# Front half of a streaming-encoder block: another order of K, V and transposes, and four staging buffers for the input weights

## The chip, the cores and the metric

The kernel runs on all eight cores of one Trainium2 chip. Each core works through the whole sequence of one of four batch elements, and owns half of its queries: two cores share a batch element. The cores don't talk to each other. The time is that of the slowest core, in microseconds on the device; a profile is one execution, recorded on the slowest core (here core 2).

## The reference

```python
def reference(x, ...):                       # x: (4, 8192, 1024) float32
    h = rms_norm(x, norm_mix_g)
    z = h @ w_in                             # 1024 -> 2568 columns: u, v (512 each), q, k, v_b (512 each), 8 forget logits
    u_a, v_a = gelu(z[u]), gelu(z[v])
    out_a = spatial_gating(u_a, v_a, ...)    # u * (W_s LN(v) + b), in blocks of 128 positions, 8 heads
    out_b = forgetting_attention(q, k, v_b, f_logit)   # softmax(q k^T / 8 + c[t] - c[s]) v, s <= t
    x = x + concat([out_a, out_b]) @ w_out
    x = x + conv_ffn(rms_norm(x, ...), ...)  # 1024 -> 2 * 2816, causal conv of width 3, SiLU gate, 2816 -> 1024
    return rms_norm(x, norm_final_g)
```

## The kernel before, in words

The kernel has a front half and a back half. The front half computes, for all 16 segments of 512 positions, the norm, its transposition and the input projection, and stores k, v, q and the gated heads in DRAM; it also converts w_out, w_up and w_down to bf16 there ("background", 37 pieces). All five engines then meet in a barrier (the semaphore s_adone), and a short phase for halo positions and the long phase of attention and feed-forward follow. The change touches the front half only.

Segments alternate. Even ones are *context* segments: the core needs only k, v and the forget logits of them. Odd ones are *own* segments, of which it computes everything. Work on PE goes in chunks of one PSUM bank; `front_chunks(p)` (line 45) lists those of segment p in order, and PE, ACT and DVE all walk this list, each taking its part. A chunk of the kinds K and Q is 8 matmuls with features as the output partitions (`feat`, L1248), one of V, VA, U and VT is 8 with positions there (`tok`, L1243), F is 32 small ones for the logits, T is 8 transposes of a tile of the *next* segment's normalised x (HBA) into a PSUM bank of two more (L1228), M are the spatial-gating matmuls (L1311), A transposes the gated result of the own segment before (L1267). Six banks form a ring for the chunks (`begin`, `N_ABANK`): a chunk waits until the one six places earlier in the ring was emptied. K, Q, VA, VT and U banks are emptied by ACT (copies L666 and L671, gelu L644, L649 and L654), V banks by DVE into VSTG (L919), the F bank and the M banks by DVE. The two banks of T and A are emptied by ACT (`tr_copy`, L601).

The order is written out by hand. In an own segment it is VA, U, V, F, then K and T alternated, Q, M; in a context segment V, F, VT, then K and T alternated, A.

DVE in segment p first turns the sums of squares of segment p+1 into a norm (`front_rs`, L823 and `rsqrt`, 12 small steps), makes the four tiles HBA of segment p+1 (`front_hb`, L830), in own segments each behind the statistics of one VA tile (`ln_stats`, L872 on), and then follows the list: V fills, F, layer norms of VA (at F) or of VAT (at VT), the gating at M (L945, L950). ACT squares segment p+2 (`front_sq`, L580) when it has done all chunks of segment p; the loads of x for segment p+2 (`load_xa`, L370) stand at the head of segment p in SP's queue. ACT also converts the background pieces (L597), one after each chunk named in BG_OWN or BG_CTX. SP's queue issues everything in program order, so a store that waits for a chunk holds up all behind it.

The opening: SP loads x of segment 0, g1, two pieces of w_in (1 MB each, eight by 128 rows of 256 columns), and then 16 constants, four of them into the buffer of segment 1's x (XA[1]); it waits for DVE's `s_constdone` (L365) before the other eight pieces and x of segment 1, since pieces have two staging buffers (WST) and the constants sit in XA[1]. DVE does all constants' conversions (L842 to L856) before the first norm, and PE waits for s_constdone too. ACT and DVE convert the ten pieces in turns (L587, L836), the last six before segment 0's chunks.

## Time and profile before

| | us |
|---|---|
| median of 3 runs (lowest, highest) | 3027.6 (3026.74, 3029.09) |
| profiled execution | 3033.89 |
| its span, first to last instruction, core 2 | 3032.4 |
| spans of the eight cores | 3012.0 to 3032.4 |
| their mean granted TensorE clock | 0.923 (core 2) to 0.937 |
| PE, DVE, ACT, POOL busy | 2487.8, 1945.0, 1809.0, 528.1 |
| front half, until its last matmul | about 709 |

The profiled execution is one more execution beside the three timed ones, and 6 us above their median. Busy times are averages over phases with different limits: POOL, for instance, does nothing at all in the front half. A row of a timeline has the start, the duration, the engine, the line, what is written from what, and in brackets how long the engine was idle before and what released it.

### The profile page before, as it was taken

To read this page: it belongs to the slowest core of one execution; us is meant where nothing else is said; L and a number is where in the kernel's file an instruction comes from. 1 tells how busy PE (TensorE), PEld (TensorE's weight loads), DVE (VectorE), ACT (ScalarE), POOL (GpSimd) and SP (SyncE) were. 2 spreads that over 40 slices of the span, in tenths; PEclk is the share of its full clock that TensorE was granted. 3 is DMA by queue.
4 is the path that set the end of the run, shared out by engine and by line. 5 is a ranking of instruction groups with operands and counts; after the bars stand their busy time and mean duration, and the time that the engine had idled before them with its cause. 6 is when DMAs were issued, how large, how long until landed. Compare 5 with 4: busy or idle time off the path is not lost.

```text
span 3032.4 us, 66082 instructions; the slowest of 8 cores (3012.0 to 3032.4 us)
## 1 busy us (share of the span) xinstructions
PE 2487.8 (82%) x20968; PEld 1134.3 (37%) x21326; DVE 1945.0 (64%) x3452; ACT 1809.0 (60%) x2350; POOL 528.1 (17%) x644
## 2 busy tenths in 40 slices
PE   2588899883587779889989988898889889888866
PEld 1244444442443334333433433343334334333322
DVE  2566666662247773796399359837963993697585
ACT  2455555541366667776777777777777777775221
POOL 0000000000112222232223222222322332232010
PEclk9799977995779999999999999999999999999899
DMA  7677776636523322443153225323431532342220
GB/s 210 180 214 201 202 202 197 196 121 212 208 75 99 123 76 78 121 139 106 45 173 111 85 82 159 94 75 124 139 104 52 172 104 85 96 140 95 66 91 28
DMA packets 233837, 384.93 MB, mean 127 GB/s; under 512 B 18704, under 2 KB 181008, under 8 KB 230304
## 3 DMA queue, kind: packets, MB, share of 16 engines
q1 hardware_dynamic: 233504, 380.69, 40.8%
q8 instruction: 185, 3.03, 0.4%
q14 instruction: 148, 1.21, 0.1%
HBM read 319.15 MB, written 61.47 MB: 126 GB/s over the span
## 4 chain that ended last, share of the span: by engine, by line
PE 41%; DVE 32%; issue 15%; ACT 5%; DMA 3%; SPq 2%; DVEq 2%; ACTq 0%; POOL 0%; PEldq 0%; POOLq 0%
PE PS L1510 10%; DVE Y L1131 8%; DVE Y L1127 8%; PE PS L1417 6%; PE PS L1397 6%; PE PS L1248 6%; PE PS L1458 4%; PE PS L1243 4%; DVE Y L1081 4%; PE PS L1500 3%; DVE VP L1028 2%; DVE ACTT L1084 2%; ACT AG L764 2%; ACT PT L788 1%; DMA WST<-w_in 1%
## 5 line engine op out<-in xcount | busy, mean ns | idle before, releaser
L788 ACT ACTIVATE PT<-PS 128x1024 bf16<-128x1024 f32 (+3 forms) x1152 | 1112.9, 995 | 307.7 <-PE PS L1397 255.1
L1500 PE MATMUL PS<-HT,WR 128*128 128x512 bf16 x2633 | 731.4, 394 | 165.5 <-ACT AG L764 107.1
L1187 POOL TENSOR_TENSOR VP<-VR,WG 128x520 bf16<-128x520 bf16 x288 | 382.1, 1327 | 1410.2 <-ACT WG L701 805.6
L1397 PE MATMUL PS<-QR,KR 64*128 64x512 bf16 (+2 forms) x2304 | 452.1, 388 | 64.9 <-ACT PT L788 52.7
L1417 PE MATMUL PS<-VP,PT 128*128 128x65 bf16 x8832 | 485.3, 197 | 11.3 <-DVE OB L1046 10.3
L1417 PEld LDWEIGHTS PS<-VP,PT 128*128 128x128 bf16 x8832 | 351.9, 99 | 256.6 <-issue 254.3
L764 ACT COPY AG<-PS 128x512 f32<-128x512 f32 x352 | 206.7, 593 | 340.3 <-DVE Y L1081 319.7
L1500 PEld LDWEIGHTS PS<-HT,WR 128*128 128x128 bf16 x2816 | 233.6, 100 | 376.2 <-issue 233.7
L1510 PE MATMUL PS<-WD,ACTT 128*128 128x512 bf16 x1330 | 335.8, 378 | 8.8 <-DVE ACTT L1084 4.8
L1205 POOL COPY AG<-AHALO 128x2 f32<-128x2 f32 x352 | 155.2, 456 | 1039.0 <-DVE Y L1081 745.7
L1028 DVE TENSOR_TENSOR VP<-VR,WG 128x520 bf16<-128x520 bf16 x288 | 207.6, 721 | 180.1 <-PE PS L1417 167.3
L1127 DVE TENSOR_SCALAR Y<-AG,WC,BC 128x512 f32<-128x512 f32 x352 | 284.0, 807 | 52.2 <-ACT AG L764 43.7
L1397 PEld LDWEIGHTS PS<-QR,KR 64*128 64x128 bf16 x2304 | 114.2, 93 | 519.3 <-issue 513.8
L1131 DVE SCALAR_TENSOR_TENSOR Y<-AG,WC,Y 128x512 f32<-128x512 f32 x352 | 274.8, 781 | 37.4 <-DVE Y L1127 0.9
L1134 DVE SCALAR_TENSOR_TENSOR Y<-AG,WC,Y 128x512 f32<-128x512 f32 x352 | 271.0, 770 | 37.1 <-DVE Y L1131 0.5
L1248 PE MATMUL PS<-HTA,WIN 128*128 128x512 bf16 x744 | 206.6, 433 | 91.2 <-DVE VSTG L919 89.5
L1075 DVE TENSOR_TENSOR X<-X,PS 128x512 f32<-128x512 f32 (+1 forms) x130 | 89.3, 687 | 298.9 <-PE PS L1510 186.5
L1243 PE MATMUL PS<-WIN,HTA 128*128 128x512 bf16 (+1 forms) x1568 | 265.0, 323 | 5.1 <-ACT HTA L601 2.9
L1243 PEld LDWEIGHTS PS<-WIN,HTA 128*128 128x128 bf16 x1600 | 123.6, 100 | 143.8 <-issue 51.1
L1510 PEld LDWEIGHTS PS<-WD,ACTT 128*128 128x128 bf16 x1408 | 118.2, 97 | 105.9 <-issue 7.4
L1248 PEld LDWEIGHTS PS<-HTA,WIN 128*128 128x128 bf16 x768 | 79.2, 108 | 189.6 <-issue 144.4
L666 ACT CAST KSTG<-PS 128x512 bf16<-128x512 f32 x64 | 37.9, 593 | 181.5 <-PE PS L1248 181.5
(155 smaller groups left out, 2015.5 us busy)
## 6 DMA issues: line engine op xcount, KB each, us to landing
WR<-wusc SPq DMA_DIRECT2D x176, 512.0 KB, 3.8
VR<-vsc SPq DMA_DIRECT2D x288, 130.0 KB, 2.5
KR<-ksc SPq DMA_DIRECT2D x288, 128.0 KB, 2.3
XA<-x SPq DMA_DIRECT2D x15, 2048.0 KB, 13.6
WST<-w_up SPq DMA_DIRECT2D x44, 512.0 KB, 7.4
WR<-wosc SPq DMA_DIRECT2D x16, 1024.0 KB, 5.2
X<-x SPq DMA_DIRECT2D x8, 2048.0 KB, 9.3
out<-X SPq DMA_DIRECT2D x32, 512.0 KB, 5.2
```

The costliest lines, as they stand in the source:

```text
L788: a.activation(out=PT[s % NPT][:, :, d * 128:512], in_=sc[:, :, d * 128:512], func=AF.Exp).then_inc(s_exp, 1)
L1028: v.tensor_tensor(out=VP[0][n % NPR][:, :].rearrange("p (b c) -> p b c", b=8), in0=VR[n % NVR][:, :].rearrange("p (b c) -> p b c", b=8), i ...
L1127: v.tensor_scalar(out=Y[u % 4][:, :], in0=AG[u % 4][:, 2:514], scalar1=WC[:, cj, 2:3], scalar2=BC[:, cj:cj + 1], op0=ALU.mult, op1=ALU.add ...
L1131: v.scalar_tensor_tensor(out=Y[u % 4][:, :], in0=AG[u % 4][:, 1:513], scalar=WC[:, cj, 1:2], in1=Y[u % 4][:, :], op0=ALU.mult, op1=ALU.add ...
L1134: v.scalar_tensor_tensor(out=Y[u % 4][:, :], in0=AG[u % 4][:, 0:512], scalar=WC[:, cj, 0:1], in1=Y[u % 4][:, :], op0=ALU.mult, op1=ALU.add ...
L1187: p.tensor_tensor(out=VP[1][n % NPR][:, :].rearrange("p (b c) -> p b c", b=8), in0=VR[n % NVR][:, :].rearrange("p (b c) -> p b c", b=8), i ...
L1243: i = pe.matmul(b[:, 0:w], lhsT=ht[:, k, t * 128:(t + 1) * 128], rhs=WIN[:, k, c0:c0 + w], start=(k == 0), stop=(k == 7))
L1248: i = pe.matmul(b, lhsT=WIN[:, k, c0:c0 + 128], rhs=ht[:, k, :], start=(k == 0), stop=(k == 7))
L1397: r = pe.matmul(PSUM[:, o + d * 128:o + 512], lhsT=KR[n % NKR][kr, (kb % 4) * 128:(kb % 4 + 1) * 128], rhs=QR[m % NQR][kr, d * 128:512], s ...
L1417: r = pe.matmul(PSUM[:, o:o + 65], lhsT=PT[s % NPT][:, e, q * 128:(q + 1) * 128], rhs=VP[q // 2][n % NPR][:, (kb % 4) * VW + 65 * e:(kb % ...
L1500: r = pe.matmul(b, lhsT=WR[:, q % 4, k * 256 + y * 128:k * 256 + (y + 1) * 128], rhs=HT[:, k, :], start=(k == 0), stop=(k == 7))
L1510: r = pe.matmul(b, lhsT=ACTT[:, k, x * 128:(x + 1) * 128], rhs=WD[:, k, y * 512:(y + 1) * 512], start=(k == 0), stop=(k == NCH - 1))
```

## The change

In a context segment the order becomes K0 to K3, then V and T alternated, F, VT, A; own segments keep theirs. The squares of segment p+2 are no longer made at the end of segment p but on ACT after U3 (own) or T2 (context). SP stores K ahead of V in context segments.

In the opening, pieces of w_in have four staging buffers, WST[0], WST[1] and the tiles U and VA, which are free until segment 1. The identity and g1 are loaded by ACT's DMA queue under a semaphore of their own, and PE waits for the identity alone. SP loads four pieces, the logits' weights and x of segment 1, then the 15 other constants, of which cm, sgwT and maskh go through VNT and QSTG instead of XA[1], then the other pieces. DVE scales g1, makes the norm and HBA of segment 0 and its two pieces first, and does the other constants behind. Pieces 4 to 9 are converted by POOL (GpSimd) instead of ACT and DVE. Q's first copy, M's first matmul and POOL's later work wait for s_constdone.

```diff
+SQ_OWN, SQ_CTX = ("U", 3), ("T", 2)
...
-    out += [("V", t) for t in range(4)] + [("F", 0)]
-    if not own:
-        out.append(("VT", 0))
-    for t in range(4):
-        out.append(("K", t))
-        if not last:
-            out.append(("T", t))
     if own:
+        out += [("V", t) for t in range(4)] + [("F", 0)]
+        for t in range(4):
+            out += [("K", t)] if last else [("K", t), ("T", t)]
         out += [("Q", t) for t in range(4)] + [("M", t) for t in range(4)]
-    elif p:
-        out += [("A", t) for t in range(4)]
+    else:
+        out += [("K", t) for t in range(4)]
+        for t in range(4):
+            out += [("V", t), ("T", t)]
+        out += [("F", 0), ("VT", 0)]
+        if p:
+            out += [("A", t) for t in range(4)]
...
+        WSG = [WST[0][:, :], WST[1][:, :], U[:].rearrange("p a c -> p (a c)"), VA[:].rearrange("p a c -> p (a c)")]
+        VNTF = VNT[:].rearrange("p a c -> p (a c)").bitcast(F32)
+        EYEF, CMF, SGWF = VNTF[:, 0:128], VNTF[:, 128:256], VNTF[:, 256:1280]
+        MASKF = QSTG[:].rearrange("p a c -> p (a c)").bitcast(F32)
...
             def load_win(n):
-                s = WIN_SLOTS[n]
-                if n >= 2:
-                    sp.wait_ge(s_cv[n % 2], n // 2)
...
+                s, b = WIN_SLOTS[n], n % 4
+                if n >= 4:
+                    sp.wait_ge(s_cv[b], n // 4)
...
-            sp.dma_start(out=G1[:], in_=pc("g1")).then_inc(s_const, 16)
-            load_win(0)
-            load_win(1)
-            for t, n in [(XA0[:, 0:128], "eye"), ... (FLAG[:], "flag")]:
-                sp.dma_start(out=t, in_=pc(n)).then_inc(s_const, 16)
-            sp.dma_start(out=WFS[:], ...).then_inc(s_wf, 16)
-            sp.wait_ge(s_constdone, 1)
-            load_win(2)
-            load_win(3)
+            for n in range(4):
+                load_win(n)
+            sp.dma_start(out=WFS[:], ...).then_inc(s_wf, 16)
             load_xa(1)
+            for t, n in [(FB[:], "fb"), (LNG[:], "lng"), (CMF, "cm"), (SGWF, "sgwT"), (MASKF, "maskh"),
+                         ... (FLAG[:], "flag")]:
+                sp.dma_start(out=t, in_=pc(n)).then_inc(s_const, 16)
             for n in range(4, 10):
                 load_win(n)
...
                 if own:
                     background()
                     background()
-                ring_copied(p, "V", 3)
-                sp.dma_start(out=vsc...)
-                background()
-                ring_copied(p, "K", 3)
-                sp.dma_start(out=ksc...)
-                if own:
+                    store_v()
+                    background()
+                    store_k()
                     background()
...
+                else:
+                    background()
+                    store_k()
+                    store_v()
...
+            a.dma_start(out=EYEF, in_=par_d[:, PC["eye"][0]:PC["eye"][1]]).then_inc(s_eye, 16)
+            a.dma_start(out=G1[:], in_=par_d[:, PC["g1"][0]:PC["g1"][1]]).then_inc(s_eye, 16)
             front_sq(0)
             convert_win(1)
             convert_win(3)
...
                 if p == 0:
-                    for n in (5, 7, 9):
-                        convert_win(n)
                     front_sq(1)
                 for z, (kind, t) in enumerate(front_chunks(p)):
+                    if z and p + 2 < 16 and front_chunks(p)[z - 1] == (SQ_OWN if own else SQ_CTX):
+                        front_sq(p + 2)
                     if z and p and front_chunks(p)[z - 1] in (BG_OWN if own else BG_CTX) and g < NBG:
                         convert_bg(g)
...
-                if p + 2 < 16:
-                    front_sq(p + 2)
...
+            v.wait_ge(s_eye, 32)
+            v.tensor_copy(out=ident[:], in_=EYEF).then_inc(s_ident, 1)
+            step(v.tensor_scalar(out=G1[:], in0=G1[:], scalar1=32.0, scalar2=None, op0=ALU.mult))
             front_rs(0)
             front_hb(0, 0)
             convert_win(0)
             for t in range(1, 4):
                 front_hb(0, t)
+            convert_win(2)
             v.wait_ge(s_wf, 16)
             v.tensor_copy(out=WIN[:, :, 2560:2568], in_=WFS[:]).then_inc(s_wfc, 1)
-            convert_win(2)
+            v.wait_ge(s_const, 16 * NCONST)
...
+            v.sem_inc(s_constdone, 1)
...
-                    for n in (4, 6, 8):
-                        convert_win(n)
...
+            for n in range(4, 10):
+                s, b = WIN_SLOTS[n], n % 4
+                p.wait_ge(s_wst[b], 16 * (n // 4 + 1))
+                p.tensor_copy(out=WIN[:, :, s * 256:(s + 1) * 256], in_=WSG[b].rearrange("p (k c) -> p k c", k=8)).then_inc(s_cv[b], 1)
             p.wait_ge(s_constdone, 1)
...
-            pe.wait_ge(s_constdone, 1)
+            pe.wait_ge(s_ident, 1)
...
                     elif kind == "VA":
+                        if p == 1 and t == 0:
+                            win_ready(0, 1)
...
                     elif kind == "U":
-                        if p == 1 and t == 0:
-                            win_ready(0, 1)
...
                     elif kind == "M":
+                        if p == 1 and t == 0:
+                            pe.wait_ge(s_constdone, 1)
```

## Rows read from the trace of the kernel before

**Rows 1.** The page: engines' busy time, and granted clock in 40 slices

```profile
PE 2487.8 (82%) x20968; PEld 1134.3 (37%) x21326; DVE 1945.0 (64%) x3452; ACT 1809.0 (60%) x2350; POOL 528.1 (17%) x644
...
PEclk9799977995779999999999999999999999999899
```

**Rows 2.** Stretches: length, busy PE, PEld, DVE, ACT, POOL, then PEclk, DMA share, GB/s

```profile
2.75:27.50 24.75, 0.00 (x0) 0.00 (x0) 0.00 (x0) 7.77 (x10) 0.00 (x0) 1.00 0.97 290
51.00:85.40 34.40, 13.94 (x86) 6.77 (x88) 3.68 (x3) 9.53 (x8) 0.00 (x0) 0.86 0.93 265
...
389.00:465.00 76.00, 69.40 (x398) 33.18 (x404) 49.33 (x125) 39.25 (x54) 0.00 (x0) 0.78 0.71 198
```

**Rows 3.** Timeline (start, duration in us, engine, line, tiles, count, [idle before]) up to segment 1

```profile
30.49 0.69 DVE L842 TENSOR_SCALAR G<-G 128x1024 f32<-128x1024 f32 x1 [27.96 <-DMA FLAG<-par]
...
39.02 1.28 DVE L830 SCALAR_TENSOR_TENSOR HBA<-XA,ST,G 128x1024 bf16<-128x1024 f32 x1
...
60.45 12.12 PE L1243 MATMUL PS<-WIN,HTA 128*128 128x512 bf16 x70 [1.54 <-ACT HTA L601]
...
114.08 21.66 PE L1243 MATMUL PS<-WIN,HTA 128*128 128x512 bf16 x126 [1.40 <-ACT HTA L601]
...
141.92 3.57 PE L1248 MATMUL PS<-HTA,WIN 128*128 128x512 bf16 x8 [3.99 <-DVE VSTG L919]
```

**Rows 4.** Timeline of PE: segments 4 and 5, and a short wait before

```profile
216.99 1.89 PE L1248 MATMUL PS<-HTA,WIN 128*128 128x512 bf16 x8 [2.95 <-DVE VSTG L919]
...
231.56 9.38 PE L1243 MATMUL PS<-WIN,HTA 128*128 128x512 bf16 x70
247.31 3.57 PE L1248 MATMUL PS<-HTA,WIN 128*128 128x512 bf16 x8 [6.37 <-DVE VSTG L919]
...
262.29 21.66 PE L1243 MATMUL PS<-WIN,HTA 128*128 128x512 bf16 x126
...
290.84 3.57 PE L1248 MATMUL PS<-HTA,WIN 128*128 128x512 bf16 x8 [4.70 <-DVE VSTG L919]
...
305.95 1.10 PE L1311 MATMUL PS<-VN,WMT 128*128 128x64 bf16 x32
```

**Rows 5.** Timeline of DVE in the same pair

```profile
237.31 0.69 DVE L950 TENSOR_TENSOR OA<-SQ,U 128x512 bf16<-128x512 f32 x1 [0.17 <-DVE SQ L945]
...
241.69 4.87 DVE L830 SCALAR_TENSOR_TENSOR HBA<-XA,ST,G 128x1024 bf16<-128x1024 f32 x4 [0.18 <-DVE ST L815]
...
256.64 0.69 DVE L888 TENSOR_TENSOR VNT<-VAT,LNG 128x512 bf16<-128x512 f32 x1
...
271.30 0.69 DVE L872 TENSOR_REDUCE LNS<-VA 128x8 f32<-128x512 f32 x1 [0.17 <-DVE ST L815]
...
290.01 2.48 DVE L919 CAST VSTG<-PS 128x512 bf16<-128x512 f32 x4
```

**Rows 6.** Issue of an XA load (SPq); ACT's squares, next gelu, transposes' copies; landing of XA loads

```profile
233.64 0.84 SPq L370 DMA_DIRECT2D XA<-x  x1
...
263.02 1.06 ACT L580 ACTIVATE DUMP<-XA 128x1024 bf16<-128x1024 f32 x1
...
267.80 1.55 ACT L644 ACTIVATE VA<-PS 128x512 f32<-128x512 f32 x3
...
L601 ACT COPY HTA<-PS 128x1024 bf16<-128x1024 bf16 x64 | 65.6, 1026 | 2.0 <-PE PS L1228 2.0
...
DMA to landing us min/median/max: 10.7/13.3/14.4
```

**Rows 7.** POOL and DVE side by side at 922 to 929 us, and POOL's multiplies

```profile
922.01 0.55 DVE L1127 TENSOR_SCALAR Y<-AG,WC,BC 128x512 f32<-128x512 f32 x1 [0.42 <-ACT AG L764]
...
926.72 1.48 POOL L1187 TENSOR_TENSOR VP<-VR,WG 128x520 bf16<-128x520 bf16 x1
...
927.20 1.28 DVE L1127 TENSOR_SCALAR Y<-AG,WC,BC 128x512 f32<-128x512 f32 x1
...
L1187 POOL TENSOR_TENSOR VP<-VR,WG x288: 1046/1477/2077, 805.1 to 2765.7; 128x520 bf16<-128x520 bf16 x144
```

100 lines of the change are left out of this document (47 added, 53 removed).

## The prediction

> **What bounds the kernel now.** I read the page first: PE is busy 82% of the span, but its granted clock has its low slices near the start (9, 7, 9, 9, 9, 7, 7, 9, 9, 5, 7, 7 tenths in the first twelve), and from about 900 us on it stays at 8 or 9 tenths [rows 1]. The change touches only the front half (to about 710 us), which ends in a barrier of all engines, so whatever the front saves comes off the end one for one. I then read the opening by the timeline. DVE waits 28 us for the last constant, scales constants and computes the first norm until 39.02, PE starts projecting at 60.45, segment 1 starts on PE at 114.08 and its second K chunk, which starts after a wait for DVE's fills of VSTG, at 141.92 [rows 3]. The stretch view shows the DMA engines busy 97% of the time at 290 GB/s in the first load and 93% at 265 GB/s while the last weights come [rows 2]; between them they stand still, because the weights behind two buffers wait for the constants' use.
>
> Then the steady state, one pair of segments: context segment 4 begins on PE at 231.56, own segment 5 at 262.29, and the next context segment at 305.95 + 1.1 = 307.1, so a pair takes 75.5 us. Of these PE idles 6.4 us before the first K of the context segment and 4.7 us before the second K of the own one, both times for VSTG, and the first eight matmuls after each take 3.57 us where eight take 1.89 us after an idle of 2.95 us [rows 4]. What fills VSTG is DVE, and its chain is what I add up: the own segment's gating ends at 237.31 + 0.69 = 238.0, norm statistics until 241.69 (3.7, of which about 0.2 is the wait; I use 3.5), four HBA 4.8, four V fills with F 2.7, the layer norm of VAT to 256.64 + 0.69 = 257.3 (8.2 us), a pause for the squares, the next norm statistics up to 271.30, and 18.7 us of layer norm and HBA until the V fills at 290.01 [rows 5]. The pause is there because ACT squares x only at the end of the context segment, 263.02 to 267.80, and DVE can't start its norm before [rows 6].
>
> **Steady pairs (2/3 to 12/13, six of them).** I set the start of a context segment on PE to 0. A chunk of eight matmuls is 1.75 us ((21.66 − 9.38)/7, seven chunks more in one row than in the other [rows 4]); a set of transposes comes to about 0.45 us by what is left of the 15.1 us between 290.84 and 305.95 when seven chunks and the slow start are taken out (an estimate).
> - K first: their banks are emptied by ACT, not by DVE, so K0 to K3 run 0 to 7.0 and V0 to 8.8. The wait of 6.4 us for VSTG goes. What is late next is HBA: DVE ends gating at 6.4, as before, and hb0 lands at 10.1 + 1.3 = 11.4. PE waits 2.7 us there, an idle after which the row at 216.99 still shows full speed. T0 ends at 12.0, then V1, T1, V2, T2, V3, T3 to 18.6, F and VT to 21.
> - Squares after T2 on ACT: T2's copy ends near 17.5 (1.03 us each), the four squares take 4.8 to 5.0 us, to 22.5, and behind them in ACT's queue wait T3's copy (to 23.5), VT's gelu (to 24.1) and the four copies of A. PE can't begin the own segment without T3's copy, and A2 and A3 wait for A0's and A1's: the own segment begins at about 26, against 30.7 before. Cover: the data. The XA load is issued at +2.1 and lands 13.3 us later, at +15.4 (12.8 to 16.5 by minimum and maximum), so just ahead of 17.5 [rows 6].
> - DVE from there: VT's layer norm can't start before the gelu at 24.1, so 24.1 + 8.2 + 3.5 + 18.7 + 0.7 (one fill) = 55.2 for the own segment's K1. PE would be ready at 26.1 + (290.84 − 4.7 − 262.3) = 50. PE's wait there doesn't go, it is 5.3 us where it was 4.7; I add 0.7 us for a colder start. The own segment ends 16.3 us after K1, as before: 55.3 + 16.3 + 0.7 = 72.3. A pair saves 75.5 − 72.3 = 3.2, six save **19 us**.
> - Squares in the own segment move from the end to after U3. They were off the path (DVE goes from gating, 238.0, to hb at 241.69 without a pause for them [rows 5]) and stay off it: ACT has nothing to do until K0's copy, so even a load that lands 2 us late is hidden; the background weight conversion behind them moves by 5 us and with it a load that is needed 15 us later. Without that cover it would cost its lateness. I take 0.
> - SP's new order: K's store ahead of V's, both landing long before the next reuse of KSTG (+49) or VSTG (+55). 0.
>
> **The last pair (14/15).** No squares are left, so T3's copy ends at 19.6 and A3 at 23.4: **7 us** saved on 30.7. Nothing of DVE binds there, as no HBA is made in segment 15.
>
> **The start.** Bytes by the code: x0 2.10 MB, eye and g1 0.59, four weight pieces 4.19, x1 2.10, constants 2.64, six weight pieces 6.29, x2 2.10. From 2.75 us at 290 GB/s the first three are in by 26.5, by 265 GB/s by 28.7 [rows 2]. ACT converts piece 3, copies four transposes, and PE starts near 35 instead of 60.45. Constants are in at about 45 (43 at 290, 47 at 265), the weights' last piece at 69, x2 at 76.5. SP's waits for conversions don't stop this stream as long as POOL takes under some 8 us a piece. DVE waits for the constants at 45 although segment 1's norm stands behind them in its queue: 39.02 − 30.49 = 8.5 us of constants and norm less what was taken ahead (one scaling, the identity), then four HBA 4.9, so 58. PE has done K and V0 and waits there, with no loss to the end, since ACT's squares of x2 stand ahead of T3's copy and x2 lands at 76.5. Squares 4.9, copy 1.0: segment 1 starts at 82.5 instead of 114.08, if nothing holds DVE.
> - POOL's six conversions are new, and no row has one. Bounds: 2048 elements at the fastest POOL multiply (1.046 us for 520) are 4.1 us, at 1.48 us they are 5.8 us; a copy that costs as little as ACT's or DVE's would be 2. I take 4.5, nearest to the uncontended row. Six take POOL from 49 to about 76. This itself is hidden behind x2.
> - They hold DVE up. The row at 927.20 shows DVE's tensor_scalar at 1.28 us, begun while a POOL instruction ran (926.72 to 928.20), and ending 0.28 after it; the one at 922.01, with no POOL beside it, takes 0.55 [rows 7]. If DVE only gets gaps between conversions from 49 on, its remaining 9 us (norm and HBA of segment 1) end between 82 and 88, T2's copy is late, the squares behind it too, and segment 1 starts at about 91.5. If DVE is not held at all it is 82.5. I take the middle, 87: gaps exist because a piece lands every 4 us and a conversion is about as long.
> - The Trainium skill, "SBUF — State Buffer", section "Who interferes with whom", says that a DVE instruction with two SBUF inputs or in a two-port mode and a GpSimd instruction lock each other out for a whole instruction. By that rule the 91.5 would hold, by no contention the 82.5; the row at 927.20 speaks for the rule.
>
> From segment 1's start, T3's copy, gelu and DVE's chain lead to K1: 87 + 0.6 + 8.2 + 3.5 + 18.7 + 0.7 = 118.7 instead of 141.92: **23 us** saved (19 to 28).
>
> **Sum.** 23 + 19 + 7 = 49. The profiled execution took 3033.9 us with a span of 3032.4; the median of the runs is 3027.6. Against the span: 2983. Against the median: 3027.6 − 49 = 2979.
>
> **Rivals.**
> 1. The squares find x late in context segments (or whatever else lies in ACT's way), by some 3 us. For: the load lands only 2 us ahead, and in a busier DMA stretch not even that. Against: the median. Each microsecond goes through T3's copy and VT's gelu into DVE's chain and K1, so a pair saves nothing: 23 + 0 + 7 = 30, 2998.
> 2. DVE is locked out fully at the start: 19 + 19 + 7 = 45 or, with POOL at 5.8 us, a few less: 2985.
> 3. PE becomes the bound in the pairs: its own work is 21.7 + 9.4 + 16 chunks and transposes, about 60 us, and a pair would save up to 12. For: all waits for VSTG were blamed on the order. Against: DVE's chain in a pair adds up to 60 too and crosses PE's twice. 23 + 6 × 10 + 7 = 90, 2938.
> 4. Slower than before: a PE with fewer gaps is granted less clock. On this core the stretch 389 to 465 already ran at 0.78 with PE busy 69 of 76 us [rows 2], against 0.9 or more later [rows 1]. Inside the front that costs 2 us a pair. But if it carries on in the later phases, which PE bounds, each 100 us at 0.78 instead of 0.95 cost some 18 us, and 49 us are gone after 270 us of it. Against: the later phases' density isn't changed. 3040.
> 5. The change doesn't do what it says, since the stream of weights, not the constants, sets segment 1's start: x2 lands only at 90. The start saves 11, total 37, 2991.
>
> **Numbers.** Forecast 0.50 (own range 2970 to 2988), rival 1 0.17, rival 2 0.12, rival 3 0.05, rival 4 0.05, rival 5 0.08, no change to speak of 0.03. About 0.2% (6 us) is what a measurement of this kernel tells from no change. Range: from half way to rival 3, 2958, to just above rival 1, 3002. Faster 0.92, within 0.2% 0.03, slower 0.05.
>
> **What would show it.** Right: segment 1's first tok matmul at 83 to 92 us, its second K at 114 to 123; context segments that take 26 us on PE with a wait of about 3 us before T0 for HBA; a wait of about 5 us before the own segment's second K for VSTG, unchanged; pairs of 72 us; DVE's tensor_tensor and scalar instructions between 49 and 76 us longer than their usual durations; ACT's VT gelu right behind the squares. Wrong: ACT idle for XA's load ahead of the squares in context segments (rival 1); no wait before the own K1 (rival 3); the granted clock under 0.9 after 900 us (rival 4); DMA idle between 28 and 76 us, or POOL's conversions longer than 6 us, which would move segment 1's start.

## The result: 2986.3 us, and the profile after

The changed kernel takes 2986.29 us (median of 4 runs, 2984.48 to 2987.82) where the kernel before takes 3027.17 beside it: the ratio is 0.9865 [0.985, 0.9879], a gain of 41 us. The forecast was 2979 with a range of 2958 to 3002. (Executions in which one half of the cores ran at a lower clock are left out, here and below.) The profiled execution of the changed kernel took 2985.78 us, and its slowest core, core 6, has a span of 2984.2.

The page of the changed kernel, for the lines that answer to [rows 1]:

```profile
PE 2501.7 (84%) x21326; PEld 1130.8 (38%) x21326; DVE 1948.0 (65%) x3449; ACT 1806.0 (61%) x2347; POOL 539.9 (18%) x650
...
PEclk8899999975889999999999999999999999999999
```

The work is the same, in a shorter span. After the first third the granted clock is at 9 tenths everywhere, so nothing of rival 4 (a lower clock in the later phases) shows.

Which stage gained is told by marks in PE's timeline, taken on all eight cores of the profiled execution of each kernel: the start of the M products that close segment 1, those that close segments 3, 5, ... 13 and 15 (neighbouring marks are one pair apart), and the end of the last matmul of the front half. Means over the cores, in us:

```
                         before   after   forecast    measured
M products of segment 1   157.7   128.4    -23         -29.3
a pair (six of them)       74.8    72.8     -3.2 each   -2.0 each (-12.0)
last pair                  66.8    61.3     -7          -5.5
end of the front half     702.1   655.3    -49         -46.8
rest of the span         2319.3  2321.9      0          +2.6
```

The start gained more than forecast, the pairs less. The table compares one execution of each kernel, with a gain of 44.2 us in the mean span (3021.5 to 2977.2), where the medians say 41. These 3 us are not lost to the slowest core: it lies 11 us above the mean in the profiled execution before (3032.4) and 7 in the one after (2984.2). The profiled execution of the kernel before was a long one, 3033.89 against a median of 3027.17, and that of the changed kernel has the lowest mean span of its four executions, 2977.2 against 2978.4 to 2980.1.

The opening, in the timeline of the changed kernel (core 6), to be read beside [rows 3]:

```profile
34.62 8.95 PE L1257 MATMUL PS<-HTA,WIN 128*128 128x512 bf16 x32 [1.44 <-ACT HTA L611]
46.63 0.48 DVE L864 MEMSET VNT<- 64x512 f32 x1 [15.91 <-DMA FLAG<-par]
53.45 0.17 DVE L825 TENSOR_TENSOR ST<-ST 128x4 f32<-128x4 f32 x1
...
54.09 1.89 POOL L1184 CAST WIN<-WST 128x2048 bf16<-128x2048 f32 x1 [2.50 <-DMA WST<-w_in]
54.26 1.74 DVE L825 TENSOR_TENSOR ST<-ST 128x4 f32<-128x4 f32 x1
57.52 6.59 DVE L840 SCALAR_TENSOR_TENSOR HBA<-XA,ST,G 128x1024 bf16<-128x1024 f32 x4 [0.18 <-DVE ST L827]
58.75 1.89 POOL L1184 CAST WIN<-U 128x2048 bf16<-128x2048 f32 x1 [2.76 <-DMA U<-w_in]
58.95 1.01 PE L1237 MATMUL PS<-ident,HBA 128*128 128x128 bf16 x8 [13.66 <-DVE HBA L840]
71.09 1.89 POOL L1184 CAST WIN<-WST 128x2048 bf16<-128x2048 f32 x1 [2.68 <-DMA WST<-w_in]
77.09 1.06 ACT L590 ACTIVATE DUMP<-XA 128x1024 bf16<-128x1024 f32 x1 [10.43 <-DMA XA<-x]
83.32 23.09 PE L1252 MATMUL PS<-WIN,HTA 128*128 128x512 bf16 x128 [13.07 <-ACT HTA L611]
```

Read it from the end. PE starts segment 1 at 83.32 instead of 114.08, after waiting 13.07 us for a copy of HTA. That copy stands behind the squares, whose first waited 10.43 us for XA from DMA and ran at 77.09. So x2's landing sets the start of segment 1 in this kernel. Core 6 is the latest of the eight here: in the mean of the cores the squares of x2 begin at 75.6 and segment 1 at 81.8 (before: 114.4). Above that lies what the forecast feared: POOL's conversions take 1.89 us (four of the six; the others 1.96 and 2.33), and POOL waits 0.65 to 2.89 us for each piece after the first. A small DVE operation that begins beside one (54.26, against 54.09 on POOL) lasts 1.74 us where the same operation at 53.45 takes 0.17, and the four HBA tiles take 6.59 where they took 4.87 [rows 5]. DVE is held, but done long before 77.

The same stretch as one row (length, then busy PE, PEld, DVE, ACT, POOL, granted clock, DMA share, GB/s):

```profile
0.00:83.00 83.00, 25.93 (x168) 13.69 (x168) 29.87 (x64) 28.80 (x41) 12.06 (x10) 0.86 0.95 275
```

Before, the DMA engines stood still from about 29 to 41 us, between the two stretches of [rows 2] (their share is 0.03 from 29 to 37 us and 0.00 up to 39); now they are busy 95% of the time up to segment 1, at 275 GB/s. The load stream is the bound of the changed kernel's opening.

One pair, segments 2 and 3 of core 6, to be read beside [rows 4 to 6]:

```profile
203.12 1.10 PE L1322 MATMUL PS<-VN,WMT 128*128 128x64 bf16 x32
215.82 0.92 PE L1237 MATMUL PS<-ident,HBA 128*128 128x128 bf16 x8 [2.97 <-DVE HBA L840]
216.53 3.29 PE L1252 MATMUL PS<-WIN,HTA 128*128 128x512 bf16 x8
223.45 1.06 ACT L590 ACTIVATE DUMP<-XA 128x1024 bf16<-128x1024 f32 x1
228.22 0.99 ACT L611 COPY HTA<-PS 128x1024 bf16<-128x1024 bf16 x1
229.12 0.60 ACT L661 ACTIVATE VAT<-PS 128x512 f32<-128x512 f32 x1
229.47 0.49 PE L1276 MATMUL PS<-ident,OA 128*128 128x128 bf16 x4 [2.10 <-ACT HTA L611]
229.82 0.69 DVE L880 TENSOR_REDUCE LNS<-VAT 128x8 f32<-128x512 f32 x1 [3.92 <-ACT VAT L661]
231.31 22.52 PE L1252 MATMUL PS<-WIN,HTA 128*128 128x512 bf16 x128
260.74 3.35 PE L1257 MATMUL PS<-HTA,WIN 128*128 128x512 bf16 x8 [4.73 <-DVE VSTG L924]
275.63 1.10 PE L1322 MATMUL PS<-VN,WMT 128*128 128x64 bf16 x32
```

The wait of 6.37 us for VSTG ahead of the first K [rows 4] is gone, and one of 2.97 for HBA stands before the first transposes. The squares (223.45) show no wait for XA, so the load is in time. Behind them, in ACT's queue, come T3's copy and VT's gelu, and DVE, which has been idle for 3.92 us, begins VAT's layer norm at 229.82. The wait before the own segment's second K is there as before, 4.73.

In offsets from the end of the M products, means over the first six pairs and eight cores:

```
                        before    after   forecast   e3     e7
own segment starts       30.3     27.0      26       25.0   23.4
its second K starts      58.8     56.5      55.2     54.6   53.0
next M products end      74.8     72.8      72.3     71.5   67.5
own start to second K    28.6     29.5      29.2     29.6   29.6
second K to the end      16.0     16.3      17.1     16.9   14.5
```

(e3 and e7 are experiments below. The M products take 1.1 us, and a pair ends with them.) From the own segment's start to its second K takes 29.5 to 29.6 us in all three kernels with the new order: this is DVE's chain, started by VT's gelu, of norms, HBA and V fills.

### The profile page after: what moved, and what is told of

Read it like the earlier page. It is cut to its first block, busy times and chain, and to the rows that moved or that the text cites. A ratio compares the mean times of both kernels' runs of the same rounds, so it can differ in the third digit from the quotient of the medians.

```text
span 2984.2 us, 66441 instructions; the slowest of 8 cores (2971.7 to 2984.2 us)
## 1 busy us (share of the span) xinstructions
PE 2501.7 (84%) x21326; PEld 1130.8 (38%) x21326; DVE 1948.0 (65%) x3449; ACT 1806.0 (61%) x2347; POOL 539.9 (18%) x650
## 4 chain that ended last, share of the span: by engine, by line
PE 40%; DVE 33%; issue 15%; ACT 6%; SPq 3%; DMA 2%; DVEq 2%; ACTq 0%; POOL 0%; PEldq 0%; POOLq 0%
PE PS L1521 10%; DVE Y L1136 8%; DVE Y L1132 8%; PE PS L1428 6%; PE PS L1408 6%; PE PS L1469 4%; PE PS L1257 4%; DVE Y L1086 4%; PE PS L1511 3%; PE PS L1252 3%; DVE VP L1033 2%; ACT AG L776 2%; DVE ACTT L1089 1%; ACT PT L800 1%; DVE X L1075 1%
## 5 line engine op out<-in xcount | busy, mean ns | idle before, releaser
L1511 PE MATMUL PS<-HT,WR 128*128 128x512 bf16 x2816 | 773.8, 394 | 158.1 <-ACT AG L776 111.5
L1521 PE MATMUL PS<-WD,ACTT 128*128 128x512 bf16 x1408 | 353.0, 380 | 3.4 <-DVE ACTT L1089 3.3
L1252 PE MATMUL PS<-WIN,HTA 128*128 128x512 bf16 (+1 forms) x1600 | 272.6, 323 | 13.1 <-ACT HTA L611 13.1
L1257 PE MATMUL PS<-HTA,WIN 128*128 128x512 bf16 x768 | 186.8, 400 | 36.3 <-DVE VSTG L924 34.9
L1252 PEld LDWEIGHTS PS<-WIN,HTA 128*128 128x128 bf16 x1600 | 123.3, 100 | 145.9 <-issue 33.7
L1469 PE MATMUL PS<-WR,OUTT 128*128 128x512 bf16 x512 | 141.1, 400 | 17.6 <-ACT OUTT L744 17.0
L1089 DVE TENSOR_TENSOR ACTT<-Y 128x512 bf16<-128x512 f32 x176 | 121.8, 692 | 19.1 <-DVE Y L1086 0.9
```

The lines of the kernel that those rows point to most:

```text
L1252: i = pe.matmul(b[:, 0:w], lhsT=ht[:, k, t * 128:(t + 1) * 128], rhs=WIN[:, k, c0:c0 + w], start=(k == 0), stop=(k == 7))
L1257: i = pe.matmul(b, lhsT=WIN[:, k, c0:c0 + 128], rhs=ht[:, k, :], start=(k == 0), stop=(k == 7))
L1511: r = pe.matmul(b, lhsT=WR[:, q % 4, k * 256 + y * 128:k * 256 + (y + 1) * 128], rhs=HT[:, k, :], start=(k == 0), stop=(k == 7))
L1521: r = pe.matmul(b, lhsT=ACTT[:, k, x * 128:(x + 1) * 128], rhs=WD[:, k, y * 512:(y + 1) * 512], start=(k == 0), stop=(k == NCH - 1))
```

## The experiments

Each is timed or profiled beside the kernel before, and each diff is against the changed kernel unless it says otherwise. The ratios are to the kernel before.

**The opening alone (e1).** The new opening, with the segments' chunks and SP's stores in the old order and the squares at the end of each segment.

```
 def front_chunks(p):        # as in the kernel before
...
-                    if z and ... front_chunks(p)[z - 1] == (SQ_OWN if own else SQ_CTX):
-                        front_sq(p + 2)
...
+                if p + 2 < 16:
+                    front_sq(p + 2)      # at the end of the segment
```

> The new opening with the old chunk order and the squares at the end of every segment. If the parts simply add (segment 1's M chunks 29 us earlier by the opening, pairs at their 74.8 us, last pair as before), the time is 3027 - 29 = 2998. My theory: in segment 0 the change's own placing of the squares before T3's copy costs time, since x2 lands only at 77 us; without it DVE's norm of segment 2 starts at about 82 us, the second K of segment 1 comes at about 106 and M1 at about 121 instead of 128 to 131. Then the time is 3027 - 37 = 2990. Pairs 74 to 75 us in either case.

Measured: a ratio of 0.9899 [0.9862, 0.9936], the lowest of its times 2993.49 us. The M products of segment 1 start at 120.5 (mean of the cores), the pairs are 74.8 and the last pair 66.8, both as before. So the opening by itself gains 37 us at segment 1, against 29 in the full change: the squares in the middle of segment 0 cost 8 to 9 us there, since they hold T3's copy until x2 has landed.

**The order alone (e2).** The kernel before, with K first and V alternated with transposes in context segments, the squares mid-segment and SP's new order of stores.

```
 (against the kernel before)
-    else:   V0..V3, F, VT, K0, T0, K1, T1, K2, T2, K3, T3, A0..A3     # in words
+    else:   K0..K3, V0, T0, V1, T1, V2, T2, V3, T3, F, VT, A0..A3     # as in the change
...
+                    if z and ... front_chunks(p)[z - 1] == (SQ_OWN if own else SQ_CTX):
+                        front_sq(p + 2)
...
-                if p + 2 < 16:
-                    front_sq(p + 2)      # at the end of the segment
```

> The old opening with the new chunk order, SP's new order and the squares mid-segment. By my sum: six pairs save 2.0 us each and the last 5.6, and segment 1 gains about 2 because K runs ahead while x1 is still being loaded: 3027 - 20 = 3007. A rival, in which the shorter pairs only come from the opening (a different phase of loads against work), expects pairs of 74.8 and 3020 or more.

Measured: 3013.84 us, ratio 0.9946 [0.9927, 0.9966]. Pairs of 72.9 and a last pair of 61.2, as in the change; segment 1's M products at 159.5 against 157.7, so the start loses 2 us where 2 were expected to be gained. In the pairs the parts add up: the order and the squares' place give 12 + 5.5 us without the new opening. At the start they don't: e1 gains 37.2 us there and e2 loses 1.9, and together they gain 29.3 and not 35. Only with the new opening does T3's copy of segment 0 wait behind the squares for x2: in e2 the squares start right behind T2's copy (105.84 on core 0, no wait for XA), in the change they wait 8.2 us in the mean of the cores.

**The context squares at the end of the segment (e3).**

```
-                    if z and ... front_chunks(p)[z - 1] == (SQ_OWN if own else SQ_CTX):
+                    if own and z and ... front_chunks(p)[z - 1] == SQ_OWN:
                         front_sq(p + 2)
...
+                if p + 2 < 16 and not own:
+                    front_sq(p + 2)      # behind the last chunk
```

> The changed kernel with the squares of context segments at the end of the segment again (own segments keep them after U3). Theory A: in the change the squares sit between T2's and T3's copies and hold T3's copy and VT's gelu, which start DVE's chain to the next V fills; moved behind, VT's layer norm starts 3 us earlier and DVE's norm no longer waits in turn, so a pair takes 70 to 71 us instead of 72.8, and segment 0 doesn't wait for x2: M1 8 us earlier. Time about 2963 to 2967. Theory B: the early squares are what spares DVE its pause of 10 us; at the end they bring the pause back and hold VA's gelus by 5 us: pairs of 74 to 75, time 2995 to 3000 less what segment 0 gains.

Measured: ratio 0.983 [0.9778, 0.9881], from two executions that are far apart, 2970.11 and 2987.89 us. The ratio alone doesn't separate e3 from the change, at 0.9865 [0.985, 0.9879]; the marks do, and e5 below has the same ones. Segment 1's M products at 119.5 instead of 128.4; pairs 71.5 instead of 72.8; front half over at 638.7 instead of 655.3. Against e1, the same opening with the old order and pairs of 74.8, the new order is worth 3.3 us a pair, and the context squares' place mid-segment takes 1.3 of them back. The squares mid-segment are a part of the change that loses: the new order frees DVE's chain, and the squares, ahead of T3's copy and VT's gelu, hold its start. A pair of e3 (core 0, timeline):

```profile
346.56 0.63 PE L1239 MATMUL PS<-ident,HBA 128*128 128x128 bf16 x8 [2.79 <-DVE HBA L842]
358.05 0.60 ACT L661 ACTIVATE VAT<-PS 128x512 f32<-128x512 f32 x1 [1.58 <-PE PS L1254]
360.10 21.66 PE L1254 MATMUL PS<-WIN,HTA 128*128 128x512 bf16 x126
389.88 3.57 PE L1259 MATMUL PS<-HTA,WIN 128*128 128x512 bf16 x8 [5.92 <-DVE VSTG L926]
405.70 1.10 PE L1324 MATMUL PS<-VN,WMT 128*128 128x64 bf16 x32
```

VT's gelu waits only for PE's own product, and the own segment starts 25.0 us after the pair does instead of 27.0. The wait for VSTG grows to 5.92 (5.7 in the mean, 4.9 in the change), since PE reaches it earlier while DVE's chain from the gelu on stays as long. Of the 2.0 us gained at the own start, 1.3 arrive at the end of the pair.

**The old order with squares mid-segment (e4).** SP's stores are in the old order too, so e4 differs from e1 by the squares' place alone.

```
 def front_chunks(p):        # as in the kernel before
...
 SQ_CTX = ("T", 2)           # as in the change: squares stay behind T2
```

> The changed kernel with the old chunk order of context segments (V, F, VT, K and T alternated), squares still after T2 (now the second last transposition). Theory A (DVE's chain sets the pair, whatever PE does first): VT's layer norm is done before the squares, the norm starts about 4 us earlier than before, PE's own segment begins 4 us later, and a pair takes 71 to 73 us although PE waits for V fills before the first K as it did: time 2975 to 2985. Theory B (the order of K and V is what saves): pairs stay at 74 to 75 us, 2992 to 3000.

One of its nine executions counts, with 2999.48 us, and there is no ratio; the profile is another one, of which only cores 4 to 7 are read. On them the pairs are 74.7 and the last 66.8, as in e1 and in the kernel before. The timeline (core 4) shows why:

```profile
362.70 3.57 PE L1247 MATMUL PS<-HTA,WIN 128*128 128x512 bf16 x8 [6.18 <-DVE VSTG L914]
380.57 1.07 PE L1266 MATMUL PS<-ident,OA 128*128 128x128 bf16 x8 [5.77 <-ACT HTA L601]
382.46 22.98 PE L1242 MATMUL PS<-WIN,HTA 128*128 128x512 bf16 x128
```

The wait for VSTG before the context K stays (6.18), and a wait of 5.77 us for T3's copy, held by the squares, has replaced the one before the own K. The squares had been said to spare DVE its pause; moving them alone turns one wait into another, and the order is what gains.

**x2 ahead of the last weights (e5).** On top of e3, x2's load is issued ahead of weight piece 6 instead of behind piece 9, and in segment 1 the two background weight loads ahead of the next XA load.

```
 for n in range(4, 10):
+    if n == 6:
+        load_xa(2)
     load_win(n)
...
                 if p == 1:
                     load_bg(0)
                     load_bg(1)
+                if p and p + 2 < 16:     # was ahead of the two lines above
+                    load_xa(p + 2)
```

> The kernel with the context squares at the end, and besides: x of segment 2 is loaded ahead of the last four weight pieces, and in segment 1 the two w_out pieces are loaded ahead of x of segment 3. Theory: with the squares behind, segment 1 is set by x2's landing (77 us, then squares and DVE's norm and chain) and, on ACT, by the first w_out piece (92.6 us), which holds U's gelus. Both come earlier, so M of segment 1 starts at about 114 to 116 instead of 117 to 122 (mean 119.5), pairs stay at 71.5: 4 to 5 us less than with the squares at the end alone. Rival: the weights' stream is the bound, pieces 6 and 7, now 8 us later, hold VA and U, and nothing is gained or 2 us are lost.

Measured: 2969.48 us, ratio 0.9799 [0.9758, 0.984]. Segment 1's M products at 119.5, as in e3. The timeline (core 0):

```profile
71.78 0.69 DVE L884 TENSOR_REDUCE LNS<-VAT 128x8 f32<-128x512 f32 x1 [2.05 <-ACT VAT L663]
105.46 3.09 PE L1261 MATMUL PS<-HTA,WIN 128*128 128x512 bf16 x7 [10.79 <-DVE VSTG L928]
```

With x2 early and its squares done at 76 (82 in e3), the second K of segment 1 still starts at 105.46 (e3: 105.83), 33.7 us after the layer norm of VAT began, and PE waits 10.79 us for it (2.79 in e3). DVE's chain from 71.8 on is the bound here, and x2's landing is not: DVE is still busy with VAT's layer norm until 82.3 when the squares are ready. The theory that an earlier landing gains fell.

**POOL converts each piece twice (e6).**

```
-            p.tensor_copy(...)
+            p.tensor_copy(...).then_inc(s_px, 1)
+            p.wait_ge(s_px, n - 3)
+            p.tensor_copy(...)
```

> The changed kernel with each of POOL's six conversions made twice over (3.8 us a piece instead of 1.9), which doubles the time for which POOL can hold DVE. Theory: DVE is held while POOL runs, but all of it lies under the wait for x2: HBA of segment 1 is ready some 4 to 8 us later, at 68 to 72 instead of 64, the squares still start when x2 lands at 77, and segment 1 starts on PE within 1 us of 83.3. If the hold weren't hidden, or the full lock of my rival 2 held with the conversions back to back, segment 1 would start at 87 to 91.

The timeline of core 3, with the first of x2's squares on core 0 as the last row:

```profile
54.77 1.89 POOL L1185 CAST WIN<-WST 128x2048 bf16<-128x2048 f32 x1
54.95 1.72 DVE L826 TENSOR_TENSOR ST<-ST 128x4 f32<-128x4 f32 x1
63.53 11.28 DVE L841 SCALAR_TENSOR_TENSOR HBA<-XA,ST,G 128x1024 bf16<-128x1024 f32 x4 [0.18 <-DVE ST L828]
83.20 16.99 PE L1255 MATMUL PS<-WIN,HTA 128*128 128x512 bf16 x65 [4.46 <-ACT HTA L612]
...
78.47 1.06 ACT L591 ACTIVATE DUMP<-XA 128x1024 bf16<-128x1024 f32 x1
```

With POOL's work doubled the four HBA tiles take 11.28 us, instead of 6.59 in the change and 4.87 in [rows 5]. The cost to DVE is real and grows with POOL's work. On core 3 x2's landing still covers it: segment 1 starts at 83.20. But core 3 is not the rule, and 83.32 was the latest core of the change. On five of the eight cores, core 0 among them, the squares of x2 wait for no load at all: they start right behind T2's copy, so there DVE's lateness sets the start. In the mean of the cores segment 1 starts at 83.8 where the change has 81.8, and its M products at 130.3 where the change has 128.4. Twice the hold is covered in part, and some 2 us come through, where less than 1 was expected. One execution: 2988.51 us.

**Constants between the weights (e11).** The constants' loads stand between weight pieces 1 and 2 instead of behind piece 3, the logits' weights and x of segment 1.

```
 load_win(0); load_win(1)
+load the 15 constants                    # in words
 load_win(2); load_win(3)
 load WFS; load_xa(1)
-load the 15 constants
```

> The changed kernel with the 15 constants loaded where they stood before, behind the first two weight pieces and ahead of the other two, of the logits' weights and of x of segment 1; DVE, POOL and the four buffers are as in the change. Theory: the sum of bytes up to x2 is the same and nothing in the stream waits, so x2 lands at 77 us again, segment 1 starts on PE at 83 and M of segment 1 stays at 127 to 131. What the opening gained came from a stream that no longer stands still for 14 us and waits for no conversion, not from the constants' new place. Rival: constants in front push PE's first chunks and x1's norm back by the 8 to 9 us of their loading, and segment 1 starts 5 us later or more.

The timeline (core 0):

```profile
43.96 9.28 PE L1259 MATMUL PS<-HTA,WIN 128*128 128x512 bf16 x31 [1.44 <-ACT HTA L613]
76.74 1.06 ACT L592 ACTIVATE DUMP<-XA 128x1024 bf16<-128x1024 f32 x1 [13.72 <-DMA XA<-x]
82.97 7.26 PE L1254 MATMUL PS<-WIN,HTA 128*128 128x512 bf16 x26 [16.35 <-ACT HTA L613]
```

PE's first K moves from 34.62 to 43.96, but x2 is squared at 76.74 and segment 1 starts at 82.97 (82.4 in the mean of the cores, 0.6 later than in the change); the one execution takes 2985.97 us. So "constants loaded behind" is worth almost nothing, and a stream without a stop is what gains. No run separates what lets the stream go on: four staging buffers, XA[1] kept free of constants, and POOL's conversions, which wait for nothing on DVE or ACT.

**Extra matmuls in PE's waits (e7).** On top of e3, PE runs products of weights with weights while it would wait: 12 before a context segment's first transposes, 24 before an own segment's second K. They go to a bank that is written again before it is read, and are not used. (Ahead of the second `warm` stands a `tr_begin`, which waits until that bank is free; the cut leaves it out.)

```
+def warm(m, n):
+    for k in range(n):
+        pe.matmul(bank(6 + m % 2), lhsT=WIN[:, k % 8, 1536:1664],
+                  rhs=WIN[:, k % 8, 2048:2560], start=True, stop=True)
...
+    if t == 0 and p >= 3 and p % 2 == 1:
+        warm(m, 12)                          # ahead of T0
...
+    if kind == "K" and t == 1 and own and 3 <= p < 15:
+        warm(fr.tr[(p, "T", 1)], 24)         # ahead of the own K1
```

> The kernel with the context squares at the end, and besides 12 extra matmuls of 512 columns ahead of PE's wait for the first HBA tile in each context segment from 2 on, and 24 ahead of its wait for V fills before the second K in own segments 3 to 13; their results are overwritten unread. They fill two idle stretches of 2.8 and 5.9 us so that PE stays at full clock. Theory: the slow matmuls behind a wait (3.57 us for eight instead of 1.89, transposes 1.06 instead of 0.61, then some 0.5 more) are the 2.3 us that pairs take above DVE's chain, so pairs fall from 71.6 to 69.5 us and six pairs save 12 us. Rival: DVE's chain sets the pair whatever PE's clock, and the filler only warms PE: pairs unchanged within 0.3 us, or longer if the extra matmuls overrun the wait.

Measured: 2945.85 us (2943.79 to 2948.28), ratio 0.9714 [0.9681, 0.9746]. Pairs 67.5 instead of e3's 71.5, twice the gain that was expected, last pair 59.7, front half over at 612.2. The timeline (core 0):

```profile
332.69 2.75 PE L1237 MATMUL PS<-WIN 128*128 128x512 bf16 x12
335.65 0.61 PE L1245 MATMUL PS<-ident,HBA 128*128 128x128 bf16 x8 [0.21 <-DVE HBA L842]
371.19 5.34 PE L1237 MATMUL PS<-WIN 128*128 128x512 bf16 x24
377.29 1.89 PE L1265 MATMUL PS<-HTA,WIN 128*128 128x512 bf16 x8 [0.75 <-DVE VSTG L926]
390.71 1.10 PE L1333 MATMUL PS<-VN,WMT 128*128 128x64 bf16 x32
```

The eight matmuls of K1 take 1.89 us where they take 3.57 in e3. The stretch from 200 to 560 us as one row each (columns as above), first e3:

```profile
200.00:560.00 360.00, 306.90 (x2007) 155.14 (x2040) 254.52 (x631) 197.45 (x275) 0.00 (x0) 0.93 0.69 215
```

and e7:

```profile
200.00:560.00 360.00, 345.87 (x2337) 176.71 (x2380) 269.16 (x665) 208.25 (x290) 0.00 (x0) 1.00 0.71 218
```

The granted clock is 1.00 instead of 0.93. By the table of offsets above, 1.6 of the 4.0 us are gained up to the own segment's start and 2.4 between its second K and the end, while DVE's chain between them is the same 29.6 us. DVE's work is unchanged, and only PE's idle time is filled: the idle time cost more than its own length, since the work behind it ran at a lower clock.

**Half the extra matmuls (e12).** The same with 6 and 12.

```
-        warm(m, 12)
+        warm(m, 6)
...
-        warm(fr.tr[(p, "T", 1)], 24)
+        warm(fr.tr[(p, "T", 1)], 12)
```

> The kernel with the context squares at the end and half of the extra matmuls: 6 ahead of the first HBA wait, 12 ahead of the own segments' second K, which leaves PE idle for about 1.5 and 3.3 us there instead of 0.2 and 0.75. Theory: short idles cost nothing and only long ones bring the slow stretch, so pairs stay near 67.5 us with half of the extra work. Rival: any idle of 3 us before the second K still brings part of the slow stretch, and pairs take 69 to 71 us. It also shows once more whether a PE that is kept busy falls to the 0.83 clock for whole pairs, as four cores did with the squares after T2.

Measured: 2960.11 us, ratio 0.9764 [0.9745, 0.9784], pairs 69.0. The timeline (core 0):

```profile
338.84 0.61 PE L1245 MATMUL PS<-ident,HBA 128*128 128x128 bf16 x8 [1.50 <-DVE HBA L842]
380.46 3.17 PE L1265 MATMUL PS<-HTA,WIN 128*128 128x512 bf16 x8 [3.33 <-DVE VSTG L926]
```

Half the matmuls give 2.5 of the 4.0 us of a pair, and the two places differ. Ahead of T0 six do what twelve did: PE idles 1.50 us and goes on at full speed, and the own segment starts at +23.4 as in e7. Ahead of the own K1 twelve do less: from the second K to the end it takes 16.0 us, against 14.5 in e7 and 16.9 in e3. Of the 48 second Ks of six pairs on eight cores, all behind an idle of 2.99 to 3.34 us, ten take 1.89 us for their eight matmuls and 38 take 2.8 to 3.6. So the theory that short idles cost nothing holds for 1.5 us here and fell for 3.

**Extra matmuls in the kernel before (e10).** 26 ahead of the context K0 and 20 ahead of the own K1.

```
 (against the kernel before)
+    if kind == "K" and t == 0 and not own and p:
+        warm(..., 26)
+    if kind == "K" and t == 1 and own and 3 <= p < 15:
+        warm(..., 20)
```

> The kernel before with extra matmuls in its two waits for V fills: 26 ahead of the first K of context segments, 20 ahead of the second K of own ones; nothing else is changed. Theory: its waits of 6.4 and 4.7 us cost it the same slow stretches, so pairs fall from 74.8 to about 71.5 to 72: as much as the new order gives, without any of it. 3027 - 20 = 3007. Rival: DVE's pause for the squares sets the pair, and pairs stay within 1 us of 74.8.

Measured: 3004.84 us, ratio 0.9907 [0.988, 0.9933], pairs 71.5 instead of 74.8. The timeline (core 0):

```profile
306.40 5.78 PE L1226 MATMUL PS<-WIN 128*128 128x512 bf16 x26
312.94 1.89 PE L1252 MATMUL PS<-HTA,WIN 128*128 128x512 bf16 x8 [0.76 <-DVE VSTG L919]
```

With no change of order, filling the waits gains 3.3 us a pair: more than the change's 2.0, and as much as the new order with its squares at the end (e3 against e1).

**The change with the same extra matmuls (e9).** The squares stay mid-segment here.

```
+        warm(m, 12)                          # as in e7
...
+        warm(fr.tr[(p, "T", 1)], 24)
```

> The changed kernel as it is (context squares after T2) with the same extra matmuls: 12 ahead of the first HBA wait of each context segment, 24 ahead of the second K of own segments. Theory: the clock's slow stretches behind PE's waits cost each pair about 4 us, wherever the squares stand, so pairs fall from 72.8 to about 69, and the time from 2986 to 2962. Rival: the filler only helped with the squares at the end, where PE's waits were the longest; here pairs fall by less than 1.5 us.

Measured: 2994.96 us, ratio 0.9878 [0.9798, 0.9957], no better than the change, where 2962 was expected. On cores 0 to 3 the pairs are 69.9, a gain of 2.9 us each, but on cores 4 to 7 two pairs each took 76 to 82 us and a third one 73 to 74. It was no single accident: in both other executions that count, the slowest core lies 24 to 27 us above the mean, and it is another core each time. Two stretches of core 5:

```profile
210.00:290.00 80.00, 78.14 (x410) 35.97 (x409) 49.72 (x124) 39.06 (x54) 0.00 (x0) 0.80 0.62 188
...
365.00:575.00 210.00, 200.47 (x1338) 100.95 (x1337) 152.60 (x377) 118.62 (x165) 0.00 (x0) 0.98 0.71 219
```

PE is busy 98% of the first and 95% of the second, and the clock is 0.80 and 0.98. Why these cores were granted less just then is not settled; [rows 2] shows 0.78 on the kernel before in one stretch too. Dense PE work was followed by less clock in e9 and not in e7's four runs.

**The own squares at the end (e8).**

```
-                    if z and ... front_chunks(p)[z - 1] == (SQ_OWN if own else SQ_CTX):
+                    if not own and z and ... front_chunks(p)[z - 1] == SQ_CTX:
...
+                if own and p + 2 < 16:
+                    front_sq(p + 2)
```

> The changed kernel with the squares of own segments at the end again (context segments keep theirs after T2). My prediction priced their move at nothing: DVE is still gating when they end, so pairs stay at 72.8 us and M of segment 1 is not later by more than 0.5 us. A rival: at the end they hold the K copies of the following context segment and the first transposes' copy on ACT by up to 5 us, and pairs take 1 to 3 us longer.

Pairs 73.0 (72.8), segment 1's M products at 128.9 (128.4): the forecast's 0 holds within 0.2 us a pair. The one execution that counts takes 2995.64 us, and in it the last pair took 66 to 69 us (61.3 in the change). The granted clock there is 0.80 or 0.81 on six cores and 0.86 on cores 4 and 5; here core 0:

```profile
568.00:640.00 72.00, 68.33 (x407) 32.37 (x412) 45.62 (x111) 28.58 (x41) 0.00 (x0) 0.81 0.32 105
```

where the changed kernel has

```profile
564.00:626.00 62.00, 58.08 (x404) 29.22 (x402) 44.04 (x110) 24.19 (x33) 0.00 (x0) 0.97 0.37 120
```

No squares are left in that pair, so their place is not a direct cause; the row shows the lower clock, and what brought it is not known. With one execution, 0.2 us a pair is as much as this run can say.

## Why the prediction came out 7 us low

**The start: 29.3 us where 23 were forecast.** The mechanism was right: constants in at 46.63 (45 forecast), PE's first K at 34.62 (35), the squares of x2 at 77.09 (landing at 76.5). Segment 1 starts at 83.32 on core 6 and at 81.8 in the mean, the 82.5 of the case in which nothing holds DVE, where 87 was forecast. That is 5.2 of the 6.3 us missed. The rest is 0.5 from there to the second K (31.2 us, 31.7 forecast) and the mean of the cores before, which is 0.3 later than core 2.

Two terms were mis-sized. POOL's conversion was taken at 4.5 us from POOL's multiplies; it is 1.89 at its shortest, just under the low bound of 2 (a copy as cheap as ACT's or DVE's). POOL is busy about half of the time, 11.9 of the 23.3 us from 49.64 to its last end, and DVE ends before x2 lands. The hold itself was too dear as well: with POOL busy without a pause, as rival 2 has it, e6 starts segment 1 at 83.8 in the mean and not at 91.5. The rule behind rival 2 held: by the 1.74 us at 54.26, a DVE operation that begins beside POOL's copy waits for its end. The trace agrees there with the Trainium skill, "SBUF — State Buffer", "Who interferes with whom", by which a DVE instruction with two inputs in SBUF contends with a GpSimd instruction that reads SBUF, for a port pair that is locked and not shared. Rival 5, the stream landing x2 at 90, did not come: its squares begin at 75.6 in the mean. (Its price was off: x2 at 90 gives a second K at about 128 by the forecast's own terms, which saves 14 us and not 11.) The DMA engines had also not stood still for all of 27.5 to 51 us, as the prediction has it, but for some 12 us of it.

The squares ahead of T3's copy were seen as the cover that hides DVE's lateness. e1 and e3 show their other side: they cost 8 to 9 us at segment 1. The forecast has this cost in its sum, since segment 1 starts behind them there too, but doesn't name it as a loss.

**The six pairs: 12 us where 19 were forecast.** The forecast pair was 72.3, the mean is 72.8, and the two errors lie in two steps.
- The pair before: 75.5 came from a single pair of one core [rows 4]; the mean of all cores is 74.8. That is 0.7 of the 1.2 us missing per pair. Pairs of this kernel come in two sizes, 72.3 to 72.4 us where the own K1 waits for 3.35 us or less and runs at full speed, and about 75 where it waits for 4.7 or more (76 to 78 in the stretches of cores 2 and 3 at a clock near 0.8); the one that was read is of the long kind.
- The wait of 2.7 us for hb0 was priced at no clock ("an idle after which the row at 216.99 still shows full speed"). The wait is 2.97, and the V chunk behind it takes 3.29 us instead of 1.89, the transposes 0.92 instead of 0.61. T2's copy is 1.7 us later than worked out (squares at 19.2 after the M products, where 17.5 was forecast), so T3's copy, the gelu and the own segment (27.0 where 26 was forecast) come late, and the second K (56.5 where 55.2 was forecast). The end gives part of it back, 16.3 us from the second K where 17.1 was forecast, and 0.5 us remain. The row at 216.99 was no exception in its own trace: in the kernel before, all ten own K1s behind an idle of 2.95 to 3.35 us take 1.89 us. But in the changed kernel the work is slow behind all 48 waits for HBA, and these are 2.63 to 3.14 us long, and in e12 behind 38 of 48 waits of 2.99 to 3.34. So the length of an idle alone doesn't tell; what else decides, no run here shows.

What held: the wait before the own K1 stayed (4.93 in the mean, 5.3 forecast), the XA load was in time, so rival 1 did not come, and DVE's chain from gelu to K1 set the pair, so rival 3 (60 us pairs) did not come either. But "DVE's chain crosses PE's twice" hides what e7 shows: the 16 to 17 us from the second K to the end are PE's, and the first of them ran slowly because of the waits. A pair can be shortened by 4 us with DVE's work unchanged. One part of the mechanism was wrong: the prediction puts DVE's pause down to the late squares and moves them after T2. By e4 that gives nothing in the old order, and by e3 it costs 1.3 us a pair in the new one. There the pause is gone with the squares at the end as well: they are done at 365.7, before VAT's layer norm ends at 366.9, since VT now stands right ahead of them.

**The last pair: 5.5 us where 7 were forecast**, the same step, the wait for HBA priced at no clock: e2 has the same 61.2, and with that wait filled e7 has 59.7, which is the 7 us less. **Own squares: 0**, within 0.2 us a pair in e8's one execution. **SP's order: 0**, which no run tests: it goes along with the chunks' order in e1, e2 and e4.

**The rest of the kernel gave back 2.6 us**, where 0 was forecast. No experiment settles this. The mean rest of the span is 2316.8 in e10, 2319.2 in e2, 2323.6 in e3, 2323.9 in e1 and 2325.3 in e7: it is shorter with the old opening and longer with the new one, in the other runs too (2321.9 at least), and a cause was not isolated.

So of the 8 us between forecast and result (49 against 41), 2.2 come from the front half, where 6.3 more at the start stand against 7 less in the pairs and 1.5 less in the last one, 2.6 from behind it, and some 3 from the choice of the executions: those that were profiled differ by more than the medians do. The near hit of the total is partly luck.

## What to carry to other kernels

Count a wait of PE by what the next matmuls lose too, and don't carry the price of an idle of about 3 us from one place in a loop to another: here it was nothing in one place and 1.4 us or more in the other. Filling waits with unused matmuls gained 2.5 to 4.0 us of a pair of 71 to 75 us in three kernels (e7, e12, e10), and a fourth (e9) lost it again to a lower clock. Before moving a block of work into an in-order queue, name what stands behind it there: the squares were hidden only while nothing needed T3's copy. Take the pair or loop that a forecast starts from as a mean over cores. Among these the fastest is e7: new opening, new order, context squares at the end and filled waits, 2945.85 us against 2986.29 of the change and 3027.5 of the kernel before.

## What the runs showed of the hardware

- POOL's conversion of 128x2048 from float32 to bf16 takes 1.89 us at its shortest and in most cases, with single ones up to 3.0 (e6). POOL's multiply of 520 elements takes 1.48 us at its median [rows 7]; scaled to 2048 elements this would be 5.8, three times too much.
- A DVE operation on 128x4 elements that takes 0.17 us alone takes 1.72 to 1.74 beside such a conversion, and four large ones take 6.59 us with POOL half busy, and 11.28 with POOL always busy, instead of 4.87.
- Eight matmuls take 1.89 us or 2.8 to 3.6 behind an idle of about 3 us, and the length of the idle doesn't decide: 1.89 after 2.95 [rows 4] and after nine more idles of up to 3.35 in the same kernel, but 3.29 (one chunk on) after 2.97 in the change and 3.17 after 3.33 in e12. After 4.2 us and more they are slow before every own K1 (3.57 after 5.92), after 0.75 or 1.5 they are not.
- Stretches of 70 to 80 us at a granted clock of 0.78 to 0.81 came with a busy PE on some cores and not on others with the same program (e9, and [rows 2]), and once on six of eight cores (e8).
